# PEER ranking: one pass of sixteen compare-and-multiply operations for both keys, and first row fetches at down tile 12 in place of 17

## The chip, the cores and the metric

The kernel runs on one core of a Trainium2 chip. Its time is the device time of one execution in microseconds (us). The kernel before was timed three times: 3165.57, 3166.25 and 3171.68 us, so the median is 3166.25 us.

Five engines work side by side, each on its own in-order list of instructions, and meet at semaphores: TensorE (PE, matrix products), VectorE (DVE), ScalarE (ACT), GpSimd (POOL) and SyncE (SP, which issues most DMAs). POOL issues the indirect DMAs that fetch rows by index.

## The reference, cut to what matters

A trunk of two layers over 512 tokens of width 1024: layer 0 is attention and then PEER, layer 1 is a gated MLP and then PEER. The change lies in PEER, which stands in both layers. For each token, PEER has 8 heads; each head scores 128 keys twice, takes the best 16 of each, forms sums of pairs, and takes the best 16 pairs:

```
s1, i1 = lax.top_k(sc[:, :, 0], 16)
s2, i2 = lax.top_k(sc[:, :, 1], 16)
top, ci = lax.top_k((s1[..., :, None] + s2[..., None, :]).reshape(...), 16)
e1 = take_along_axis(i1, ci // 16);  e2 = take_along_axis(i2, ci % 16)
idx = e1 * 128 + e2
hid = gelu(einsum('td,thkd->thk', xb, expert_down[idx]))
out = einsum('thk,thkd->td', softmax(top) * hid, expert_up[idx])
```

The step that the change rewrites is the lookup of e1 and e2: from the place of each chosen pair to the two key numbers.

## The kernel before, in words

The tokens lie in four groups of 128 (`tt` 0 to 3). The kernel treats them in two ways. For the 128 tokens of group 0 it fetches the chosen rows of the expert tables by index, 128 "down" rows and 128 "up" rows per token; one indirect DMA brings one row for each of the 128 tokens. For the 384 tokens of the other groups it computes all 16384 experts densely, as products with the whole tables, and multiplies by a gate that is zero for experts not chosen.

One PEER layer on PE runs through 16 query tiles (`PQ`), 128 down tiles (`PDOWN`, tile number `h`) and 128 up tiles. A dense tile is 24 products (`columns_step`, lines 278 to 280), from a weight tile of 512 KB that SP loads into a ring of four (`raw_ring`), ACT casts to a high part (line 239) and POOL subtracts to a low part `weights_lo` (line 245). Both splits run two tiles ahead: in step `h` ACT and POOL prepare tile `h+2`.

DVE does the routing. `route(tt, between)` finds the top 16 of each key (lines 1410 to 1426), the pair sums (1432, 1434), the top 16 pairs (1438 to 1454), the two places in each pair (1458 to 1469), and then the lookup, once per key: a comparison of 2048 places with 0..15 (`L1472`), a product with the key numbers (`L1474`), and a sum over 16 (`L1476`). `link` makes DVE wait for its own instruction. `between` is a point at which DVE does some of the row products ("dots", line 1397), each of which needs one fetched row. `route(0)` runs first and gives the expert numbers of the fetched rows (lines 1488 and 1489, semaphore `experts`); then come `route(1)` to `route(3)` with 17 points each, over which 60 dots are spread.

POOL's list has in step `h` the split of tile `h+2` and then the row fetches (`gather_down(k)`, line 1248) that `GATHER_DOWN_AT` puts at `h`. Fetch 0 waits for `experts`; fetch `k` of 6 and above waits for dot `k-6`, as six buffers go round. Fetches 0 to 5 stand at tiles 17, 17, 18, 18, 19, 19; later ones stand three tiles behind `dot_tile`, which spreads 60 dots from tile 19 over 51 tiles.

After route 3 DVE shifts the scores (line 1494), ACT takes the exponential (line 1200, in its list at down tile 69), and DVE normalises (lines 1497 to 1502). PE waits for this behind down tile 70 (`TURN_TILE`): there it transposes the expert numbers and gates of the three dense groups (line 1339, "the turn" below). From tile 73 on, 48 units of gates follow (lines 1325, 1194, 1183, 1514, 1515), with 60 more dots.

Of the kernel before, what the change touches and what calls it, by code (L numbers as in the profile page):

```python
# [21 lines left out]
BF16 = mybir.dt.bfloat16  # L22
ALU = mybir.AluOpType
ACT = mybir.ActivationFunctionType
AX = mybir.AxisListType

P = 128
# [16 lines left out]
PH = 8  # L44
KEYS = 128
TOPK = 16
# [30 lines left out]
DOWN_RING, UP_RING = 6, 7  # L77
# [36 lines left out]
def build(nc, weight_tiles, down0, down1, up0, up1, x_t, gains, key_t, masks, consts, lam_in, ws_t, b_sp, out_t):  # L114
# [4 lines left out]
    with ExitStack() as ctx:  # L119
# [14 lines left out]
        arena = sb("arena", [P, 16384])  # L134
        side = sb("side", [P, 2048])
# [5 lines left out]
        ident, ones, block_ones, iota = cst[:, 0, :], cst[:, 1, :], cst[:, 2, :], cst[:, 3, :]  # L141
# [854 lines left out]
        e1 = arena[:, 8192:8704].rearrange("p (t k) -> p t k", t=TT)  # L996
        e2 = arena[:, 8704:9216].rearrange("p (t k) -> p t k", t=TT)
# [6 lines left out]
        tif = side[:, 512:640].bitcast(BF16).rearrange("p (s k) -> p s k", s=2 * PH)  # L1004
# [1 line left out]
        ca = side[:, 896:1024].bitcast(U32)  # L1006
        cb = side[:, 1024:1152].bitcast(U32)
        caf_flat, cbf_flat = side[:, 1152:1280], side[:, 1280:1408]
        caf_half, cbf_half = side[:, 640:704].bitcast(BF16), side[:, 704:768].bitcast(BF16)
        caf = caf_half.rearrange("p (h k) -> p h k", h=PH)  # L1010
        cbf = cbf_half.rearrange("p (h k) -> p h k", h=PH)
        ranks = side[:, 1952:1960].bitcast(BF16)
        deep_f, index_f = side[:, 256:384], side[:, 384:512]
        gsum = side[:, 1408:1440].rearrange("p (t h) -> p t h", t=TT)
        experts_f = side[:, 1440:1568]
# [6 lines left out]
        oph_flat, opl_flat = (a.rearrange("p b c t -> p (b c t)") for a in (oph, opl))  # L1022
        oh1 = oph_flat[:, 0:2048].rearrange("p (b t i) -> p b t i", b=2, i=KEYS)
        eq2 = oph_flat[:, 2048:4096].rearrange("p (b t i) -> p b t i", b=2, i=KEYS)
        picked = arena[:, 6144:7168].bitcast(BF16).rearrange("p (h k a) -> p h k a", h=PH, k=TOPK)
        oh2 = arena[:, 6144:8192].rearrange("p (b t i) -> p b t i", b=2, i=KEYS)
        up_hi = [oph_flat[:, o:o + DC * TD].rearrange("p (c t) -> p c t", t=TD) for o in (0, 4096)]
        up_lo = [opl_flat[:, o:o + DC * TD].rearrange("p (c t) -> p c t", t=TD) for o in (0, 4096)]
# [28 lines left out]
        ROUTE_DOTS, UNIT_DOTS, TAIL_DOTS = 60, 60, 8  # L1057
# [10 lines left out]
        def dot_tile(k):  # L1068

            if k < ROUTE_DOTS:  # L1070
                return 19 + k * 51 // ROUTE_DOTS
            k -= ROUTE_DOTS
            if k < UNIT_DOTS:
                return UNIT_TILE[k * UNITS // UNIT_DOTS]
            k -= UNIT_DOTS
            return UNIT_TILE[-1] + 1 + k

        def after_dot(k):

            return dot_tile(k) + (3 if k < ROUTE_DOTS else 1)  # L1080

        GATHER_DOWN_AT = [17 + k // 2 if k < DOWN_RING else after_dot(k - DOWN_RING) for k in range(P)]
        UP_ORDER = [6] + [(P - DOWN_RING + i) % DOWN_RING for i in range(DOWN_RING)]
        GATHER_UP_AT = [PDOWN - 4] + [dot_tile(P - DOWN_RING + i) + 1 for i in range(DOWN_RING)]
        GATHER_UP_AT += [PDOWN + RANK_TILE[j - UP_RING] + 1 for j in range(UP_RING, P)]
# [149 lines left out]
        def peer_pool(pool, layer):  # L1235
# [27 lines left out]
            for h in range(PDOWN + PUP):  # L1263
                ahead_lo(pool, n0 + PQ + h)
                for k in range(P):
                    if GATHER_DOWN_AT[k] == h:
                        gather_down(k)
# [94 lines left out]
        def peer_dve(dve, layer):  # L1362
            s, was, n0 = peer, WAS[layer], N_PEER[layer]
# [19 lines left out]
            def link(ins):  # L1383

                links[0] += 1
                ins.then_inc(s.dve, 1)
                dve.wait_ge(s.dve, links[0])
# [9 lines left out]
                dve.tensor_tensor_reduce(out=row, in0=row, in1=x_rows, scale=1.0, scalar=0.0, op0=ALU.mult, op1=ALU.add,  # L1397
                                         accum_out=hid_g[:, k:k + 1]).then_inc(s.dotted, 1)

            i16 = ranks[:, None, None, :].to_broadcast([P, PH, TOPK, TOPK])  # L1400

            def dot_until(n):

                while dots[0] < n:
                    dot()

            def route(tt, between):

                for hp in range(2 * PH):
                    last = dve.max(tv[:, hp, 0:8], score[:, tt, hp, :])  # L1410
                link(last)
                between()
                for hp in range(2 * PH):
                    last = dve.max_index(ti[:, hp, 0:8], tv[:, hp, 0:8], score[:, tt, hp, :])
                link(last)
                between()
                for hp in range(2 * PH):
                    last = dve.match_replace(score[:, tt, hp, :], tv[:, hp, 0:8], score[:, tt, hp, :], NEVER)
                link(last)
                between()  # L1420
                for hp in range(2 * PH):
                    last = dve.max(tv[:, hp, 8:16], score[:, tt, hp, :])
                link(last)
                between()
                for hp in range(2 * PH):
                    last = dve.max_index(ti[:, hp, 8:16], tv[:, hp, 8:16], score[:, tt, hp, :])
                link(last)
                between()
                dve.tensor_copy(tif, ti)

                first_keys = tv.rearrange("p (h two) k -> p h two k", two=2)
                dve.tensor_tensor(cand_wide, first_keys[:, :, 0, 0:WIDE, None].to_broadcast([P, PH, WIDE, TOPK]),
                                  first_keys[:, :, 1, None, :].to_broadcast([P, PH, WIDE, TOPK]), ALU.add)
                link(dve.tensor_tensor(cand_deep, first_keys[:, :, 0, WIDE:TOPK, None].to_broadcast([P, PH, TOPK - WIDE, DEEP]),
                                       first_keys[:, :, 1, None, 0:DEEP].to_broadcast([P, PH, TOPK - WIDE, DEEP]), ALU.add))
                ci3 = ci.rearrange("p (h k) -> p h k", h=PH)
                for h in range(PH):
                    last = dve.max(top[:, tt, h, 0:8], cand[:, h, :])
                link(last)
                between()  # L1440
                for h in range(PH):
                    last = dve.max_index(ci3[:, h, 0:8], top[:, tt, h, 0:8], cand[:, h, :])
                link(last)
                between()
                for h in range(PH):
                    last = dve.match_replace(cand[:, h, :], top[:, tt, h, 0:8], cand[:, h, :], NEVER)
                link(last)
                between()
                for h in range(PH):
                    last = dve.max(top[:, tt, h, 8:16], cand[:, h, :])  # L1450
                link(last)
                between()
                for h in range(PH):
                    last = dve.max_index(ci3[:, h, 8:16], top[:, tt, h, 8:16], cand[:, h, :])
                link(last)
                between()

                dve.tensor_scalar(ca, ci, 4, None, ALU.logical_shift_right)
                link(dve.tensor_scalar(cb, ci, 2, None, ALU.logical_shift_right))
                dve.tensor_copy(index_f, ci)  # L1460
                dve.tensor_copy(caf_flat, ca)
                link(dve.tensor_copy(deep_f, cb))
                between()
                link(dve.scalar_tensor_tensor(out=caf_flat, in0=deep_f, scalar=float(WIDE * TOPK // DEEP - WIDE), in1=caf_flat,
                                              op0=ALU.subtract, op1=ALU.max))
                link(dve.tensor_scalar(deep_f, caf_flat, float(DEEP), float(WIDE * (TOPK - DEEP)), ALU.mult, ALU.add))
                link(dve.scalar_tensor_tensor(out=deep_f, in0=caf_flat, scalar=float(TOPK), in1=deep_f, op0=ALU.mult, op1=ALU.min))
                dve.tensor_copy(caf_half, caf_flat)
                link(dve.tensor_tensor(cbf_half, index_f, deep_f, ALU.subtract))
                tif2 = tif.rearrange("p (h two) k -> p h two k", two=2)  # L1470
                for half, (rank, dst) in enumerate(((caf, e1), (cbf, e2))):
                    link(dve.tensor_tensor(picked, rank[:, :, :, None].to_broadcast([P, PH, TOPK, TOPK]), i16, ALU.is_equal))  # L1472
                    between()
                    link(dve.tensor_tensor(picked, picked, tif2[:, :, half, None, :].to_broadcast([P, PH, TOPK, TOPK]), ALU.mult))  # L1474
                    between()
                    link(dve.tensor_reduce(dst[:, tt, :].rearrange("p (h k) -> p h k", h=PH), picked, AX.X, ALU.add))  # L1476
                    between()

            points = [0]

            def route_dots():

                points[0] += 1
                dot_until(ROUTE_DOTS * points[0] // (3 * 17))

            link(dve.tensor_copy(ranks, iota[:, 0:TOPK]))
            route(0, lambda: None)
            link(dve.scalar_tensor_tensor(out=experts_f, in0=e1[:, 0, :], scalar=float(KEYS), in1=e2[:, 0, :], op0=ALU.mult, op1=ALU.add))
            dve.tensor_copy(experts, experts_f).then_inc(s.experts, 1)
            for tt in range(1, TT):  # L1490
                route(tt, route_dots)

            for tt in range(TT):
                last = dve.tensor_tensor(g_all[:, tt], top[:, tt], top[:, tt, :, 0:1].to_broadcast([P, PH, TOPK]), ALU.subtract)
# [6 lines left out]
            for tt in range(1, TT):  # L1501
                last = dve.tensor_tensor(g_all[:, tt], g_all[:, tt], gsum[:, tt, :, None].to_broadcast([P, PH, TOPK]), ALU.mult)
            last.then_inc(s.routed, 1)
            dve.wait_ge(s.turned, was["turned"] + 1)
            for q in range(3):
                last = dve.tensor_copy(columns_t[:, q, :], ps[:, 2 + q, 0:TD])
# [44 lines left out]
            for v in range(PUP):  # L1551
                g, k = v // 8, v % 8
# [345 lines left out]
```

## Time and profile before

| what | value |
|---|---|
| median of three runs | 3166.25 us |
| profiled execution: its own time | 3171.12 us |
| profiled execution: span | 3169.4 us |
| mean granted TensorE clock | 0.992 |
| PE busy | 98% of the span |
| DVE busy | 70% |
| POOL busy | 60% |
| ACT busy | 43% |

The busy share of an engine is an average over the whole span. In a row of the timeline stand the start (us from the span's start), the length (us), the engine, the line of the kernel, the operation, the tiles it writes and reads, the shapes, and how many instructions were merged; in brackets, how long the engine was idle before it and what released it. In a row of groups stand the count, the busy time in us, the mean of one in ns, and the idle time before them.

### The profile page before, as it was taken

Reading aid. Unit: us, or ns where it says so; the run is one execution under the profiler, and the core shown is the slowest. Engines: PE = TensorE matmul, PEld = TensorE weight load, DVE = VectorE, ACT = ScalarE, POOL = GpSimd, SP = SyncE. Lnnn points to the kernel's source line nnn. Section 1 sums busy time; section 2 is a strip of 40 time slices with the busy share of each in tenths; the row PEclk is TensorE's granted clock in tenths of the full one; section 3 lists DMA queues with packets and bytes.
Section 4 is the critical chain, followed back from the end, with each engine's and each line's share of the span. In section 5 each row is a group of like instructions: output and inputs, shape, how many; then the busy total and the mean of one; then the engine's idle time right before and its main releaser. Section 6 shows DMA issues by size and latency. Waiting matters only on the chain.

```text
span 3169.4 us, 46588 instructions
## 1 busy us (share of the span) xinstructions
PE 3109.2 (98%) x17852; PEld 2952.2 (93%) x17852; DVE 2234.0 (70%) x4043; ACT 1374.0 (43%) x2507; POOL 1901.3 (60%) x1072
## 2 busy tenths in 40 slices
PE   8998999999999999999999999999999999999999
PEld 6766899999999999999988888999999999999999
DVE  5455556997775699999842323779967747999996
ACT  4354323336886333333343332333378853333332
POOL 3322547996656666666454654589866666666663
PEclk9998999999999999999999999999999999999999
DMA  3211237998999899999633222388989998999994
GB/s 130 74 34 35 99 104 253 317 327 274 342 335 349 327 354 357 345 357 352 242 107 100 80 100 90 126 293 319 315 304 342 341 362 319 342 360 351 346 349 169
DMA packets 260509, 801.86 MB, mean 253 GB/s; under 512 B 24000, under 2 KB 73152, under 8 KB 260032
## 3 DMA queue, kind: packets, MB, share of 16 engines
q1 hardware_dynamic: 186560, 530.41, 47.7%
q0 software_dynamic: 73728, 268.47, 22.3%
q8 instruction: 142, 2.33, 0.3%
q14 instruction: 79, 0.65, 0.1%
HBM read 699.17 MB, written 99.61 MB: 252 GB/s over the span
## 4 chain that ended last, share of the span: by engine, by line
PE 60%; DVE 30%; issue 5%; ACT 4%; POOL 1%; DMA 1%; DVEq 0%; ACTq 0%; SPq 0%; POOLq 0%
PE banks L278 14%; PE banks L279 14%; PE banks L280 14%; DVE banks L1530 7%; DVE arena L1537 6%; PE banks L1325 5%; DVE weights_lo L245 3%; ACT operand_hi L1177 3%; DVE arena L1397 2%; PE banks L295 1%; PE banks L296 1%; PE banks L297 1%; DVE gathered_rows L1397 1%; DVE arena L1472 1%; PE banks L1290 1%
## 5 line engine op out<-in xcount | busy, mean ns | idle before, releaser
L245 POOL TENSOR_TENSOR weights_lo<-raw_ring,weights_hi 128x1024 fp32r<-128x1024 f32 x497 | 1213.0, 2441 | 869.6 <-ACT weights_hi L239 867.7
L278 PE MATMUL banks<-operand_hi,weights_hi 128*128 128x384 f32 (+1 forms) x4664 | 1608.4, 345 | 13.9 <-DVE operand_lo L1543 10.1
L279 PE MATMUL banks<-operand_lo,weights_hi 128*128 128x384 f32 (+1 forms) x4664 | 1593.0, 342 | 0.0
L280 PE MATMUL banks<-operand_hi,weights_lo 128*128 128x384 f32 (+1 forms) x4664 | 1592.9, 342 | 0.0
L278 PEld LDWEIGHTS banks<-operand_hi,weights_hi 128*128 128x128 f32 x4664 | 877.6, 188 | 42.8 <-DVE operand_lo L1543 13.7
L279 PEld LDWEIGHTS banks<-operand_lo,weights_hi 128*128 128x128 f32 x4664 | 877.8, 188 | 22.2 <-issue 1.4
L280 PEld LDWEIGHTS banks<-operand_hi,weights_lo 128*128 128x128 f32 x4664 | 877.2, 188 | 22.7
L239 ACT CAST weights_hi<-raw_ring 128x1024 fp32r<-128x1024 f32 x624 | 651.8, 1045 | 269.2 <-PE banks L280 218.0
L1177 ACT CAST operand_hi<-arena 128x384 fp32r<-128x384 f32 x256 | 130.6, 513 | 655.7 <-DVE arena L1537 649.7
L1215 ACT ACTIVATE arena<-banks 128x384 f32<-128x384 f32 x256 | 125.9, 492 | 545.7 <-PE banks L280 539.7
L1537 DVE TENSOR_TENSOR arena<-arena 128x384 f32<-128x384 f32 x256 | 320.5, 1256 | 2.5 <-DMA arena<-gate_scratch 2.5
L1260 POOL DMA_INDIRECT arena<-up,side x146 | 195.1, 1336 | 121.6 <-DVE banks L1530 110.7
L1183 ACT ACTIVATE arena<-operand_hi,side 128x128 f32<-128x128 f32 x768 | 235.3, 394 | 0.0
L1514 DVE TENSOR_TENSOR operand_hi<-banks,side 128x1024 fp32r<-128x1024 f32 x96 | 117.5, 1224 | 149.3 <-PE banks L1325 149.2
L1543 DVE TENSOR_TENSOR operand_lo<-arena,operand_hi 128x384 fp32r<-128x384 f32 x256 | 145.1, 569 | 100.9 <-ACT operand_hi L1177 89.6
L1325 PE MATMUL banks<-arena,operand_hi 128*128 128x128 f32 x1536 | 188.0, 276 | 1.6 <-ACT arena L1194 1.6
L1325 PEld LDWEIGHTS banks<-arena,operand_hi 128*128 128x128 f32 x1536 | 183.6, 192 | 4.2 <-issue 2.5
L1530 DVE SCALAR_TENSOR_TENSOR banks<-arena,side,banks 128x1024 f32<-128x1024 f32 x144 | 184.8, 1283 | 1.3
L1397 DVE CUSTOM_DVE_ANT_0 arena<-arena,banks 128x1024 f32<-128x1024 f32 x126 | 152.2, 1216 | 24.0 <-DMA arena<-down,side 22.2
L245 DVE TENSOR_TENSOR weights_lo<-raw_ring,weights_hi 128x1024 fp32r<-128x1024 f32 x127 | 155.0, 1220 | 6.1 <-ACT weights_hi L239 6.0
L1248 POOL DMA_INDIRECT arena<-down,side x126 | 131.0, 1040 | 24.6 <-issue 12.7
L1260 POOL DMA_INDIRECT gathered_rows<-up,side x74 | 97.5, 1318 | 64.7 <-DVE banks L1530 59.1
(202 smaller groups left out, 2861.9 us busy)
## 6 DMA issues: line engine op xcount, KB each, us to landing
raw_ring<-weight_tiles SPq DMA_DIRECT2D x624, 512.0 KB, 5.0
gate_scratch<-arena SPq DMA_DIRECT2D x24, 2048.0 KB, 14.4
arena<-gate_scratch SPq DMA_DIRECT2D x128, 384.0 KB, 8.7
hid_scratch<-arena SPq DMA_DIRECT2D x60, 768.0 KB, 7.2
arena<-hid_scratch SPq DMA_DIRECT2D x120, 384.0 KB, 6.6
arena<-up,side POOLq DMA_INDIRECT x146, 8.0
residual<-x_t SPq DMA_DIRECT2D x4, 512.0 KB, 7.9
arena<-key_t SPq DMA_DIRECT2D x2, 1024.0 KB, 4.8
```

The lines of the kernel that those rows point to most:

```text
L239: act.copy(wh[:, n % WRING, :], raw[:, n % RING, :]).then_inc(hi_split, 1)
L245: eng.tensor_tensor(wl[:, b, :], raw[:, n % RING, :], wh[:, b, :].bitcast(F32), ALU.subtract).then_inc(done, 1)
L278: pe.matmul(out, w_hi, x_hi[:, c, :], start=start and c == 0, stop=False)
L279: pe.matmul(out, w_hi, x_lo[:, c, :], start=False, stop=False)
L280: last = pe.matmul(out, w_lo, x_hi[:, c, :], start=False, stop=stop and c == DC - 1)
L1177: act.copy(up_hi[g % 2][:, j, :], hid_in[1 - g % 2][:, j, :]).then_inc(s.gated_hi, 1)
L1183: last = act.mul(oh2[:, u % 2, t, :], eq2[:, u % 2, t, :].bitcast(F32), columns_t[:, 2, 8 * u + t:8 * u + t + 1])
L1260: pool.indirect_dma_start(ring[UP_ORDER[j % UP_RING]], None, up_rows[layer], bass.IndirectOffsetOnAxis(ap=experts[:, j:j + 1], axis=0)).th ...
L1325: last = pe.matmul(out[:, t, :], oh1[:, b, tk, :].bitcast(F32), oh2[:, b, tk, :], start=t == 0, stop=True, skip_group_check=True)
L1397: dve.tensor_tensor_reduce(out=row, in0=row, in1=x_rows, scale=1.0, scalar=0.0, op0=ALU.mult, op1=ALU.add, accum_out=hid_g[:, k:k + 1]).th ...
L1530: dve.scalar_tensor_tensor(out=acc, in0=row, scalar=hid_g[:, j:j + 1], in1=acc, op0=ALU.mult, op1=ALU.add).then_inc(s.row_summed, 1)
L1537: dve.tensor_tensor(hid_in[b][:, j, :].rearrange("p (n t) -> p n t", n=GATE_BLOCKS), hid_in[b][:, j, :].rearrange("p (n t) -> p n t", n=GA ...
```

## The change

The lookup is rewritten and the first fetches move. Before, each key took one comparison over 128x2048, one product over 128x2048 and one sum, all linked. After, both keys' places lie interleaved in one buffer of 256 (`chosen`), and 16 operations, one for each rank `a`, compare all 256 places with `a` and multiply by the key number of rank `a`, in one instruction each (`scalar_tensor_tensor`); the result of one goes to every sixteenth element of `picked`. There is no link between the sixteen but for the last, and a point for dots behind every fourth. Then one sum per key, and one link and one point behind both. A group has 16 points in place of 17. A small cast of the ranks (line 1486) is gone.

The first six fetches stand at down tiles 12 to 14 in place of 17 to 19, and `dot_tile` counts from 14 in place of 19, which moves all 60 routing dots' fetches five tiles forward. `TURN_TILE`, the units and the rest keep their tiles.

```diff
-                return 19 + k * 51 // ROUTE_DOTS
+                return 14 + k * 51 // ROUTE_DOTS
...
-        GATHER_DOWN_AT = [17 + k // 2 if k < DOWN_RING else after_dot(k - DOWN_RING) for k in range(P)]
+        GATHER_DOWN_AT = [12 + k // 2 if k < DOWN_RING else after_dot(k - DOWN_RING) for k in range(P)]
...
-                dve.tensor_copy(caf_half, caf_flat)
-                link(dve.tensor_tensor(cbf_half, index_f, deep_f, ALU.subtract))
-                tif2 = tif.rearrange("p (h two) k -> p h two k", two=2)
-                for half, (rank, dst) in enumerate(((caf, e1), (cbf, e2))):
-                    link(dve.tensor_tensor(picked, rank[:, :, :, None].to_broadcast([P, PH, TOPK, TOPK]), i16, ALU.is_equal))
-                    between()
-                    link(dve.tensor_tensor(picked, picked, tif2[:, :, half, None, :].to_broadcast([P, PH, TOPK, TOPK]), ALU.mult))
-                    between()
-                    link(dve.tensor_reduce(dst[:, tt, :].rearrange("p (h k) -> p h k", h=PH), picked, AX.X, ALU.add))
-                    between()
+                dve.tensor_copy(caf_half, caf_flat.rearrange("p (h k) -> p h k", h=PH))
+                link(dve.tensor_tensor(cbf_half, index_f.rearrange("p (h k) -> p h k", h=PH), deep_f.rearrange("p (h k) -> p h k", h=PH),
+                                       ALU.subtract))
+                for a in range(TOPK):
+                    last = dve.scalar_tensor_tensor(out=picked[:, :, :, a], in0=chosen, scalar=float(a),
+                                                    in1=tif[:, :, a:a + 1].to_broadcast([P, 2 * PH, TOPK]),
+                                                    op0=ALU.is_equal, op1=ALU.mult)
+                    if a % 4 == 3:
+                        if a == TOPK - 1:
+                            link(last)
+                        between()
+                for q, dst in enumerate((e1, e2)):
+                    last = dve.tensor_reduce(dst[:, tt, :].rearrange("p (h k) -> p h k", h=PH), picked[:, q::2], AX.X, ALU.add)
+                link(last)
+                between()
...
-                dot_until(ROUTE_DOTS * points[0] // (3 * 17))
-
-            link(dve.tensor_copy(ranks, iota[:, 0:TOPK]))
+                dot_until(ROUTE_DOTS * points[0] // (3 * 16))
+
```

## Rows read from the trace of the kernel before

**Rows 1.** The page, part 1: busy time, share of the span, instructions.
```profile
PE 3109.2 (98%) x17852; PEld 2952.2 (93%) x17852; DVE 2234.0 (70%) x4043; ACT 1374.0 (43%) x2507; POOL 1901.3 (60%) x1072
```
**Rows 2.** Waits of PE, whole span: us in total, times, longest us.
```profile
PE banks L278 <- DVE operand_lo L1543: 10.1, 10, 1.2
...
PE banks L1339 <- DVE arena L1502: 5.3, 2, 2.6
```
**Rows 3.** Busy us by stretch, with granted clock (PEclk), DMA share, GB/s.
```profile
520.00:735.00 215.00, 213.82 (x1233) 213.20 (x1231) 210.40 (x742) 74.01 (x103) 193.66 (x111) 1.00 0.90 318
...
730.00:745.00 15.00, 12.38 (x66) 12.06 (x66) 12.83 (x25) 6.09 (x8) 10.47 (x8) 0.89 0.84 285
...
2290.00:2306.00 16.00, 13.36 (x80) 12.90 (x79) 13.84 (x27) 6.10 (x8) 12.07 (x9) 1.00 0.83 282
```
**Rows 4.** Timeline of PE: tiles 0, 70, turn, 71, first unit.
```profile
438.00 0.42 PE L278 MATMUL banks<-operand_hi,weights_hi 128*128 128x384 f32 x1
...
729.41 0.41 PE L278 MATMUL banks<-operand_hi,weights_hi 128*128 128x384 f32 x1
...
736.44 1.21 PE L1339 MATMUL banks<-constants,arena 128*128 128x128 f32 x9 [2.62 <-DVE arena L1502]
737.40 0.56 PE L278 MATMUL banks<-operand_hi,weights_hi 128*128 128x384 f32 x1
...
751.56 1.98 PE L1325 MATMUL banks<-arena,operand_hi 128*128 128x128 f32 x16
...
2298.19 1.20 PE L1339 MATMUL banks<-constants,arena 128*128 128x128 f32 x9 [2.64 <-DVE arena L1502]
...
2311.74 1.98 PE L1325 MATMUL banks<-arena,operand_hi 128*128 128x128 f32 x16
```
**Rows 5.** Timeline of DVE in layer 0's routing.
```profile
473.16 2.50 DVE L1469 TENSOR_TENSOR side<-side 128x128 bf16<-128x128 f32 x1
...
492.30 0.23 DVE L1489 CAST side<-side 128x128 uint32<-128x128 f32 x1
...
520.71 1.22 DVE L1397 CUSTOM_DVE_ANT_0 pair<-pair,banks 128x1024 f32<-128x1024 f32 x1 [25.09 <-DMA pair<-down,side]
...
578.43 4.32 DVE L1472 TENSOR_TENSOR arena<-side 128x2048 bf16<-128x2048 bf16 x1
...
732.79 0.89 DVE L1494 TENSOR_TENSOR arena<-arena 128x128 f32<-128x128 f32 x4
...
735.69 0.69 DVE L1502 TENSOR_TENSOR arena<-arena,side 128x128 f32<-128x128 f32 x3
```
**Rows 6.** Groups of DVE by form, 492 to 735 us, routes 1 to 3.
```profile
L1472 DVE TENSOR_TENSOR arena<-side 128x2048 bf16<-128x2048 bf16 x6 | 19.8, 3306 | 0.1
L1476 DVE TENSOR_REDUCE arena<-arena 128x128 f32<-128x2048 bf16 x6 | 13.7, 2280 | 0.0
...
L1474 DVE TENSOR_TENSOR arena<-arena,side 128x2048 bf16<-128x2048 bf16 x6 | 7.3, 1219 | 0.0
...
L1464 DVE SCALAR_TENSOR_TENSOR side<-side 128x128 f32<-128x128 f32 x3 | 2.7, 911 | 0.0
...
L1467 DVE SCALAR_TENSOR_TENSOR side<-side 128x128 f32<-128x128 f32 x3 | 0.9, 313 | 0.1
```
**Rows 7.** Timeline of ACT at down tile 69.
```profile
726.84 1.28 ACT L1200 ACT_TABLE_LOAD   x1
733.72 0.63 ACT L1200 ACTIVATE arena<-arena 128x512 f32<-128x512 f32 x1 [5.59 <-DVE arena L1494]
```
**Rows 8.** Timeline of POOL: splits of tiles 14 and 36, two fetches.
```profile
489.71 2.40 POOL L245 TENSOR_TENSOR weights_lo<-raw_ring,weights_hi 128x1024 fp32r<-128x1024 f32 x1 [1.49 <-ACT weights_hi L239]
...
513.08 1.09 POOL L1248 DMA_INDIRECT pair<-down,side  x1 [0.16 <-issue]
...
580.75 2.83 POOL L1248 DMA_INDIRECT gathered_rows<-down,side  x1 [0.16 <-issue]
...
584.84 2.57 POOL L245 TENSOR_TENSOR weights_lo<-raw_ring,weights_hi 128x1024 fp32r<-128x1024 f32 x1
```

More of the change, by code:

```diff
@@ L1008, in build @@
         caf_flat, cbf_flat = side[:, 1152:1280], side[:, 1280:1408]
[L1009 to L1012, printed above, removed]
+        chosen = side[:, 640:768].bitcast(BF16).rearrange("p (s k) -> p s k", k=TOPK)
+        caf_half, cbf_half = chosen[:, 0::2, :], chosen[:, 1::2, :]
         deep_f, index_f = side[:, 256:384], side[:, 384:512]
@@ L1024, in build @@
         eq2 = oph_flat[:, 2048:4096].rearrange("p (b t i) -> p b t i", b=2, i=KEYS)
-        picked = arena[:, 6144:7168].bitcast(BF16).rearrange("p (h k a) -> p h k a", h=PH, k=TOPK)
+        picked = arena[:, 6144:8192].bitcast(BF16).rearrange("p (s k a) -> p s k a", s=2 * PH, k=TOPK)
         oh2 = arena[:, 6144:8192].rearrange("p (b t i) -> p b t i", b=2, i=KEYS)
@@ L1398, in dot @@
                                          accum_out=hid_g[:, k:k + 1]).then_inc(s.dotted, 1)
-            i16 = ranks[:, None, None, :].to_broadcast([P, PH, TOPK, TOPK])
             def dot_until(n):
```

## The prediction

> **What bounds the kernel now.** I read the busy shares first: PE is at work for 98% of the span [rows 1], so only PE's idle time can be won, unless PE gets work more cheaply, which this change doesn't do. Next the waits of PE [rows 2]. The change touches one of them: at the turn behind down tile 70, line 1339 waits for DVE's line 1502 in both layers, 5.3 us in two waits. The larger sum, ten waits of about 1 us for line 1543, belongs to the up tiles, where the change has no instruction. Then the timeline of PE around the turn [rows 4]: 2.62 us idle ahead of the turn in layer 0 and 2.64 in layer 1. After the wait in layer 0 a product of tile 71 takes 0.56 us where one of tile 70 took 0.41, and the granted clock of 730 to 745 us is 0.89, so part of it ran at 1.2 GHz; in layer 1 the same stretch stays at 1.00, which is 2.4 GHz [rows 3]. From the turn to the first unit is 751.56 - 736.44 = 15.12 us in layer 0 and 2311.74 - 2298.19 = 13.55 us in layer 1 [rows 4]: the lower clock cost 1.57 us.
>
> Why is DVE late there? From 520 to 735 us it is busy 210.4 of 215 us [rows 3], so it sets the end of the routing itself. But just ahead of this it stood still for 25.09 us, waiting for the first fetched row [rows 5]: the expert numbers were ready at 492.30 + 0.23 = 492.53, and the fetch was issued at 513.08, at its place in POOL's list [rows 8], to be used at 520.71. The delay of the turn is thus 2.6 us at the end of a chain that held 25 us of waiting at its start.
>
> **The fetches, five tiles earlier.** Tiles 0 to 70 start at 438.00 and 729.41 [rows 4], so a tile is 291.41 / 70 = 4.163 us and five are 20.8 us. POOL's split in step 12 is the one at 489.71, which ends at 492.11 [rows 8]; the first fetch can go out at 513.08 - 20.8 = 492.3, if the expert numbers are there, and its row is used 7.6 us later, at 499.9. DVE's wait began at 520.71 - 25.09 = 495.62, so between the expert numbers and the wait it had 3.1 us of route 1 to do; it will still wait some 7 us, and the whole 20.8 us comes off the start of its chain. All 60 routing fetches go with it, at the same spacing, so POOL's and the DMA queues' load per tile in that stretch is what it was; SP's loads keep their steps. The unit stage keeps its tiles too, and loses nothing.
>
> **The lookup, off and on.** Routes 1 to 3 lose 19.8 us of line 1472, 7.3 of line 1474 and 13.7 of line 1476, 40.8 us in 18 instructions [rows 6]. They gain 48 compare-and-multiply operations of 256 elements and six sums. The sums are the same shape, 13.7 us. For the new operation the trace has no row. Four operations of 128 elements on two inputs take 0.89 us in a run (line 1494) and three take 0.69 (line 1502) [rows 5], so one more costs 0.20; 128 further elements at the 2280 / 2048 = 1.11 ns of line 1476 [rows 6] make 0.34 us. From below, 0.20 us is the end, if the element count cost nothing. From above, line 1464 is the same kind of instruction and averages 0.91 us where its twin, line 1467, averages 0.31 [rows 6]: it waits about 0.6 us, as operations of DVE and POOL on this stretch hold each other up. The fetch at 580.75 takes 2.83 us against 1.09 for the one at 513.08, under line 1472's 4.32 us from 578.43 [rows 5, 8]. I take 0.34 each, because four stand in a run without a wait, and one 0.6 us wait per run of four: 48 x 0.34 + 12 x 0.6 = 16.3 + 7.2 = 23.5 us. The sum is 23.5 + 13.7 = 37.2 against 40.8, so the rewriting alone gives DVE 3.6 us a layer (with 0.20 and no waits 17.5; with 0.91 each it costs 16.6).
>
> A write with a step of sixteen elements is new as well. The Trainium skill, page "SBUF — State Buffer", section "SBUF: two separate sides", says that an access which leaves a 16-byte line pays a penalty; no run here shows its size for VectorE. If it doubled the time per element, the estimate is 256 x 1.11 ns = 0.28 us more on each operation, or 13.6 us a layer, which would leave 8.2 of the 21.8 us that DVE has to spare at the turn (below).
>
> In route 0 the sixteen start where line 1469 ends, 473.16 + 2.50 = 475.66 [rows 5] (the cast that is gone buys nothing, as that line waits there for POOL anyway): 16 x 0.34 + 4 x 0.6 + 2 x 2.28 + about 0.9 for the two last steps is 13.3 us, (the last 0.9 for line 1489's 0.23 and one instruction like line 1464 or 1467), so the expert numbers come at 489.0, ahead of the 492.3 at which POOL wants them. With 0.91 us an operation they come at 495.7, and POOL, which is otherwise on time, stands 3.4 us. A split that starts on time ends at 492.11 for tile 14, which PE starts at 438.00 + 14 x 4.163 = 496.28: 4.2 us of spare, so even this is covered, less what the two fetches a tile in steps 12 to 14 need of it.
>
> **What is late next at the turn.** DVE reached line 1494 at 732.79 [rows 5]; it will at 732.8 - 20.8 - 3.6 = 708.4. Then ACT sets the end: its exponential stands in its list at tile 69, where its table load started at 726.84. The and the exponential take 1.28 + 0.63 us [rows 7], so it ends near 728.8 in place of 734.35. From there to PE's start were 736.44 - 734.35 = 2.1 us, so PE could start the turn at 730.9. It asks for it at 736.44 - 2.62 = 733.8. That is 2.9 us of spare for ACT, and for DVE 730.2 - 708.4 = 21.8 us (line 1494 has to start by 733.8 - 0.9 - 2.7). Behind the exponential in ACT's list stand the second table load, the gelu of tile 69 and the cast of tile 72; they leave earlier than before. Both waits go.
>
> **The sum.** 2.62 + 2.64 + 1.57 = 6.8 us from the profiled 3171.12 gives 3164.3. That execution is 4.9 us above the median of the runs shown, so on the median it is 3166.25 - 6.8 = 3159.4 us. The 1.57 us is what one wait of two cost in one execution: with none it is -5.3, with both -8.4, that is 3161.0 and 3157.9.
>
> **Rivals.**
>
> *The waits go, the clock gives nothing.* Where the runs before had no stretch of lower clock behind the turn, only 5.26 us are won: 3161.0. For it speaks that layer 1 shows none [rows 3]; against it, that layer 0 does, after a wait as long.
>
> *POOL becomes late.* Fetches and splits fill POOL for 193.7 of 215 us [rows 3], and the split of tile 36 ended at 584.84 + 2.57 = 587.41 [rows 8], just ahead of that tile's start at 438.00 + 36 x 4.163 = 587.87. DVE's operations hold POOL up: 2.28 us at once before, runs of up to 1.4 us now, 16 x 0.34 = 5.4 us a route in place of 2 x (2.28 + 1.22) = 7.0 [rows 6]. If the four runs fall on POOL at the wrong moments, PE waits for `weights_lo` by perhaps 0.5 to 1 us in each of six routes. That takes back 3 to 6 us: 3162.4 to 3165.4. Less holding speaks against it; the thin spare, for it.
>
> *The sixteen operations are slow: slower than before.* It is one mechanism: each of them waits for POOL's current instruction, not one in four. The spare of 21.8 us is used up at 0.45 us more on each of 48, that is 0.94 us per operation in all; at 1.00 us the turn waits as long as before. If each paid the 1.0 us by which line 1472's 3306 ns exceed the 2280 of line 1476, as many elements [rows 6], one would be 1.34 us, DVE 41 us later than I reckon, and PE would wait 41 - 21.8 = 19 us a layer: 3166 + 2 x 16.4 = 3199. POOL's 90% busy share speaks for it; against it, line 1467, close behind a like instruction, doesn't wait.
>
> *The change does not do what it says:* the first rows come as late as before, whatever the issue. Then only the 3.6 us of the lookup are won, and PE could start the turn at 736.44 - 3.6 = 732.8, still ahead of the 733.8 at which it asks. Only with operations slower than 0.49 + 1.0 / 48 = 0.51 us on average would part of the wait stay: between 3159.4 and 3166.2, say 3163. Nothing in the rows ties the 7.6 us from issue to use to the tile, so this is unlikely.
>
> **How the numbers follow.** Both waits gone with a clock gain, 3159.4: 0.54. Waits gone without it, 3161.0: 0.22. POOL late, 3162.4 to 3165.4: 0.12. Rows late, 3163: 0.04. Slow operations, above 3166: 0.08. The range goes from 3156.5, the two-clock case with 1.4 us of scatter, to 3166.0, which takes in all but the last case. 0.2% of 3166.25 is 6.3 us, about what a measurement of this kernel can tell from no change; the likeliest case lies only 0.5 us beyond it. So faster by more than that gets 0.50, within it 0.42, and slower 0.08.
>
> **What would show it.** In the waits of PE after: line 1339 without an entry, and the stretch behind the turn at clock 1.00 in both layers. In DVE's timeline: the first dot of layer 0 near 500 us with an idle time of 5 to 10 us ahead of it, and a wait of some 15 us or more ahead of the normalising, as ACT is now last. The sixteen operations at a mean below 0.6 us. Wrong would be: a wait at line 1339 above 1 us, a new wait of PE for `weights_lo`, or the sixteen above 0.94 us on average.

## The result: slower by 3.6%

The kernel after takes 3282.65 us (median of four runs, 3276.97 to 3284.36) against 3167.01 us before: a ratio of 1.0359, 95% interval 1.0347 to 1.0372. The forecast was 3159.4 us. The profiled execution took 3282.44 us, its span is 3280.7 us and its mean granted clock 0.983, against 3169.4 us and 0.992 before.

The waits of PE after, whole span (us in total, times, longest us), answer [rows 2]:

```profile
PE banks L278 <- POOL weights_lo L245: 90.0, 35, 10.6
...
PE banks L278 <- DVE operand_lo L1543: 10.2, 10, 1.2
...
PE banks L1337 <- DVE arena L1502: 0.3, 1, 0.3
```

The turn (now line 1337) no longer waits, as forecast: 0.3 us in place of 5.3. The up tiles' ten waits are what they were. But there are 35 waits for `weights_lo`, 90.0 us in all, where the kernel before has a single one:

```profile
PE banks L278 <- POOL weights_lo L245: 1.7, 1, 1.7
```

And PE is at work for longer on the same number of products; the page after, part 1, beside [rows 1]:

```profile
PE 3137.0 (96%) x17852; PEld 2970.4 (91%) x17852; DVE 2392.6 (73%) x4137; ACT 1374.6 (42%) x2507; POOL 1879.8 (57%) x1072
```

That is 3137.0 - 3109.2 = 27.8 us more, with the lower mean clock. The waits grew by 90.0 - 1.7 - 5.0 = 83.3 us. 83.3 + 27.8 = 111 us, which is what the spans differ by: these two are the loss.

Two groups of DVE after by form, whole span (count, busy us, mean ns, idle before), show where it begins; they answer [rows 6]:

```profile
L1468 DVE SCALAR_TENSOR_TENSOR arena<-side 128x256 bf16<-128x256 bf16 x128 | 203.4, 1887 | 0.3
L1476 DVE TENSOR_REDUCE arena<-arena 128x128 f32<-128x2048 bf16 x16 | 35.8, 2279 | 0.1
```

The sums cost 2.28 us, as before. The sixteen operations, reckoned at 0.49 us, take 203.4 / 128 = 1.59 us each (the mean of 1887 ns counts overlapping starts twice). A route's lookup is then 16 x 1.59 + 2 x 2.28 = 30.0 us, where the old one took 40.8 / 3 = 13.6.

Route 0 in the timeline of DVE after (start, length, engine, line, operation), beside [rows 5]:

```profile
472.57 25.33 DVE L1468 SCALAR_TENSOR_TENSOR arena<-side 128x256 bf16<-128x256 bf16 x16
497.93 4.48 DVE L1476 TENSOR_REDUCE arena<-arena 128x128 f32<-128x2048 bf16 x2
...
502.78 0.23 DVE L1489 CAST side<-side 128x128 uint32<-128x128 f32 x1
...
780.48 3.34 DVE L1494 TENSOR_TENSOR arena<-arena 128x128 f32<-128x128 f32 x4
```

POOL after, the last split on time and the first fetch, and one late fetch of route 2's stretch, beside [rows 8]:

```profile
486.60 2.40 POOL L245 TENSOR_TENSOR weights_lo<-raw_ring,weights_hi 128x1024 fp32r<-128x1024 f32 x1 [1.76 <-ACT weights_hi L239]
503.29 1.09 POOL L1246 DMA_INDIRECT pair<-down,side  x1 [14.28 <-DVE side L1489]
...
659.14 0.95 POOL L1246 DMA_INDIRECT arena<-down,side  x1 [6.28 <-DVE side L1395]
```

and PE ahead of and behind the first of them, beside [rows 4]:

```profile
497.03 0.33 PE L279 MATMUL banks<-operand_lo,weights_hi 128*128 128x384 f32 x1
...
508.14 0.66 PE L278 MATMUL banks<-operand_hi,weights_hi 128*128 128x384 f32 x1 [10.60 <-POOL weights_lo L245]
508.60 0.53 PE L279 MATMUL banks<-operand_lo,weights_hi 128*128 128x384 f32 x1
```

The expert numbers came at 503.0, POOL stood 14.28 us at its fetch with the next split behind it, and PE then stood 10.60 us and went on at the lower clock, 1.2 GHz: 0.53 us a product in place of 0.33, and a granted clock of 0.81 from 508 to 520 us. (This part of the execution lies 3.1 us earlier than in the profile before, as the split at 486.60 in place of 489.71 shows.) Later the fetches wait for dots, now line 1395. POOL's waits from 438 to 860 us have 26 of them, 69 us:

```profile
POOL arena L1246 <- DVE side L1395: 46.3, 16, 6.3
POOL gathered_rows L1246 <- DVE side L1395: 14.6, 6, 3.8
...
POOL pair L1246 <- DVE side L1395: 8.3, 4, 3.6
```

DVE reached line 1494 at 780.5, not at the forecast 708.4. In PE's own time the turn came no later than its tile; the delay had all been taken up before it, tile by tile, through POOL.

### The profile page after: what moved, and what is told of

Read it like the earlier page. It is cut to its first block, busy times and chain, and to the rows that moved or that the text cites. A ratio compares the mean times of both kernels' runs of the same rounds, so it can differ in the third digit from the quotient of the medians.

```text
span 3280.7 us, 46658 instructions
## 1 busy us (share of the span) xinstructions
PE 3137.0 (96%) x17852; PEld 2970.4 (91%) x17852; DVE 2392.6 (73%) x4137; ACT 1374.6 (42%) x2507; POOL 1879.8 (57%) x1072
## 4 chain that ended last, share of the span: by engine, by line
PE 55%; DVE 35%; issue 4%; ACT 4%; POOL 1%; DMA 1%; DVEq 0%; ACTq 0%; SPq 0%; POOLq 0%
PE banks L278 13%; PE banks L279 13%; PE banks L280 13%; DVE banks L1530 7%; DVE arena L1537 6%; DVE arena L1468 6%; PE banks L1323 5%; DVE weights_lo L245 3%; ACT operand_hi L1175 3%; DVE arena L1395 1%; PE banks L295 1%; PE banks L296 1%; PE banks L297 1%; DVE gathered_rows L1395 1%; PE banks L1288 1%
## 5 line engine op out<-in xcount | busy, mean ns | idle before, releaser
L1468 DVE SCALAR_TENSOR_TENSOR arena<-side 128x256 bf16<-128x256 bf16 x128 | 203.4, 1887 | 0.3
L1246 POOL DMA_INDIRECT arena<-down,side x126 | 123.4, 979 | 108.6 <-DVE side L1395 93.9
```

The lines of the kernel that those rows point to most:

```text
L1468: last = dve.scalar_tensor_tensor(out=picked[:, :, :, a], in0=chosen, scalar=float(a), in1=tif[:, :, a:a + 1].to_broadcast([P, 2 * PH, TOPK]),
```

## The experiments

The theory after the result had two parts: the new operation is dear by itself, through its write, and DVE's lateness reaches PE through POOL's list. The first rivals were that the operation only waits for GpSimd, and that the earlier fetches do the harm.

**1. Each form alone.** One line for each form, sixteen operations, for example:

```diff
+                last = dve.scalar_tensor_tensor(out=out_of(half, 16, a), in0=p3, scalar=float(a), in1=bcast(a), ...)   # line 70
...
+                last = dve.scalar_tensor_tensor(out=half[:, 256 * a:256 * a + 256]..., in0=p3, scalar=float(a), in1=bcast(a), ...)   # line 74
```

`out_of(half, 16, a)` is every sixteenth element from `a` on, as in the change; line 74 writes 256 elements side by side (dense). `bcast(a)` is one key number for each row of 16, broadcast.

> A kernel that only passes x through and runs each form of the new operation sixteen times, with GpSimd idle. Theory (the write step): 256 places written in bf16 at a step of 32 bytes cost 1.1 to 1.25 us a piece even alone, the same with a dense second input, and with dense writes (and the same broadcast input) 0.3 to 0.4 us. Rival (holding up by GpSimd): alone, the strided form takes 0.3 to 0.5 us like all others. Second rival (the broadcast second input or bf16 inputs): the dense write with broadcast input is as slow as the strided one.

The timeline of this kernel; the length is that of all sixteen. Lines 70 and 74 as above; 78 as 70 with a dense second input; 82, 86, 90 and 94 two-byte elements at steps of 1, 2, 4 and 8 elements; 106, 110 and 118 four-byte elements at steps of 2, 4 and 16; 126 as 118 from two-byte inputs; 130 a product of two tensors at step 16; 133 a copy of one tensor to the same places; 136 and 140 two sums that read side by side and at a step of 512 bytes; 149 ScalarE's copies to the places of line 70:

```profile
27.32 17.27 DVE L70 SCALAR_TENSOR_TENSOR half<-places,table 128x256 bf16<-128x256 bf16 x16
44.62 5.46 DVE L74 SCALAR_TENSOR_TENSOR half<-places,table 128x256 bf16<-128x256 bf16 x16
50.11 17.28 DVE L78 SCALAR_TENSOR_TENSOR half<-places,table 128x256 bf16<-128x256 bf16 x16
67.43 5.45 DVE L82 SCALAR_TENSOR_TENSOR half<-places,table 128x256 bf16<-128x256 bf16 x16
72.92 5.47 DVE L86 SCALAR_TENSOR_TENSOR half<-places,table 128x256 bf16<-128x256 bf16 x16
78.42 9.23 DVE L90 SCALAR_TENSOR_TENSOR half<-places,table 128x256 bf16<-128x256 bf16 x16
87.68 18.29 DVE L94 SCALAR_TENSOR_TENSOR half<-places,table 128x256 bf16<-128x256 bf16 x16
...
129.47 5.46 DVE L106 SCALAR_TENSOR_TENSOR full<-places_f,table_f 128x256 f32<-128x256 f32 x16
134.96 7.43 DVE L110 SCALAR_TENSOR_TENSOR full<-places_f,table_f 128x256 f32<-128x256 f32 x16
...
149.99 7.07 DVE L118 SCALAR_TENSOR_TENSOR full<-places_f,table_f 128x256 f32<-128x256 f32 x16
...
174.40 7.01 DVE L126 SCALAR_TENSOR_TENSOR full<-places,table 128x256 f32<-128x256 bf16 x16
181.45 17.28 DVE L130 TENSOR_TENSOR half<-places,table 128x256 bf16<-128x256 bf16 x16
198.76 8.90 DVE L133 COPY half<-places 128x256 bf16<-128x256 bf16 x16
207.69 4.48 DVE L136 TENSOR_REDUCE sums<-half 128x128 f32<-128x2048 bf16 x2
212.20 7.04 DVE L140 TENSOR_REDUCE sums<-half 128x128 f32<-128x2048 bf16 x2
219.28 17.30 ACT L149 COPY half<-places 128x256 bf16<-128x256 bf16 x16 [217.28 <-DVE sums L140]
```

Dense, one operation is 5.46 / 16 = 0.34 us, exactly the price that the prediction took from the rows of other operations. At the step that the change writes with, it is 17.27 / 16 = 1.08 us, and the broadcast input has no part in it (line 74 has it too, and line 78 does without it). The step in bytes is not enough to say it: two-byte elements at a step of 4 bytes are free, at 8 bytes 0.58 us, at 16 bytes 1.14; four-byte elements at 64 bytes cost only 0.44. For an operation with two inputs the write is to blame, a plain product included (line 130). But it is not the write alone: VectorE's copy, with one input, makes the same writes in 8.90 / 16 = 0.56 us (line 133). ScalarE's copies to these places take 1.08 us each; what they take side by side no run shows, and the nearest row is ScalarE's line 557 of the kernel before, twelve copies of 256 four-byte elements out of PSUM in 4.0 us. So of the 1.59 us measured in the kernel, 1.08 is there without any other engine.

**2. The new lookup, fetches left at tile 17.**

```diff
-                return 14 + k * 51 // ROUTE_DOTS
+                return 19 + k * 51 // ROUTE_DOTS
-        GATHER_DOWN_AT = [12 + k // 2 if ...
+        GATHER_DOWN_AT = [17 + k // 2 if ...
```

> The new lookup, fetches left at tile 17. Theory (DVE is late by 60 us a layer through the lookup, and POOL's list passes it on to PE): about as slow as the whole change, 3270 to 3300 us; no wait of POOL for the expert numbers, which at 503 us are ahead of 513; PE waits at the turn and for weights_lo. Rival (the early fetches are what stalls POOL): 3170 to 3190 us, with most of the loss gone.

3281.13 us, 1.0358 (1.0340 to 1.0375): as slow as both parts together. The waits of PE in this kernel:

```profile
PE banks L278 <- POOL weights_lo L245: 59.7, 29, 3.6
PE banks L1337 <- DVE arena L1502: 42.3, 2, 21.9
```

Here part of the lateness shows at the turn and part in POOL, 102 us together. Moving the fetches only moves the place where PE waits. The rival is out.

**3. The old lookup, fetches from tile 12.**

```diff
-                return 19 + k * 51 // ROUTE_DOTS
+                return 14 + k * 51 // ROUTE_DOTS
-        GATHER_DOWN_AT = [17 + k // 2 if ...
+        GATHER_DOWN_AT = [12 + k // 2 if ...
```

> The old lookup, fetches from tile 12. Theory: both waits at the turn go, 3158 to 3162 us, no wait of PE for weights_lo. Rival (fetches at tile 12 come before the expert numbers and hold POOL, or crowd it): PE waits for weights_lo, 3170 us or more.

3159.71 us, 0.9978 (0.9968 to 0.9987, ten runs). The waits of PE have no entry for the turn, and DVE's timeline shows what is late next:

```profile
722.58 0.69 DVE L1497 TENSOR_REDUCE side<-arena 128x32 f32<-128x512 f32 x1 [13.24 <-ACT arena L1200]
```

DVE now waits 13.24 us for ACT's exponential, where line 1497 waited 0.69 in the kernel before. This half of the prediction held, mechanism and size: the turn's 5.3 us and something for the clock (730 to 745 us now run at 1.00), 3167.37 - 3159.71 = 7.7 us against the kernel before as timed beside it, where 6.8 were forecast. One sign was off: the first dot waited 2.69 us for its row, not 5 to 10.

**4. The whole change, `picked` laid out by rank.** Each operation writes 256 places side by side; the sum reads at a step of 512 bytes.

```diff
-        picked = arena[:, 6144:8192].bitcast(BF16).rearrange("p (s k a) -> p s k a", s=2 * PH, k=TOPK)
+        picked = arena[:, 6144:8192].bitcast(BF16).rearrange("p (a s k) -> p s k a", s=2 * PH, k=TOPK)
```

> The whole change, but picked laid out by rank, so that each of the sixteen operations writes 256 places side by side and the sum reads at a step of 512 bytes. Theory (the write step): the operations fall to 0.34 to 0.6 us; if the sum stays at 2.3 us, 3157 to 3162 us; if the strided read makes the sum slow as well (4 times: 9 us), part of the loss stays, 3165 to 3190 us. Rival (not the write step): operations stay at 1.2 us or more and the time above 3250 us.

3212.60 us, 1.0128 (1.0106 to 1.0151): 70 us back, but more left than expected. Its two groups of DVE by form:

```profile
L1468 DVE SCALAR_TENSOR_TENSOR arena<-side 128x256 bf16<-128x256 bf16 x128 | 103.4, 871 | 0.3
L1476 DVE TENSOR_REDUCE arena<-arena 128x128 f32<-128x2048 bf16 x16 | 60.8, 3839 | 0.1
```

The operations take 103.4 / 128 = 0.81 us, not 0.34, and the sums pay for the step with 1.56 us each. A route is 6.9 us longer than with the old lookup (16 x 0.81 + 7.6 = 20.5 against 13.6). Routes 1 to 3 thus make DVE 21 us later a layer. That this should cost 3212.60 - 3159.71 = 53 us against the fetches alone, 26 us a layer, when the spare at the turn had been put at 21.8 us, was the new question.

**5. The whole change, `picked` in four-byte elements** in a buffer that is idle during the routes.

```diff
-        picked = arena[:, 6144:8192].bitcast(BF16).rearrange("p (s k a) -> p s k a", s=2 * PH, k=TOPK)
+        picked = opl_flat[:, 0:4096].rearrange("p (s k a) -> p s k a", s=2 * PH, k=TOPK)
...
+                    last = dve.tensor_reduce(..., picked[:, q::2].bitcast(F32), AX.X, ALU.add)
```

> The whole change with picked in four-byte elements in a buffer that is idle then, so the sixteen write at a step of 64 bytes and the sum reads side by side. Theory (two-byte writes at a far step are the price, not the step alone): a clean operation takes 0.44 us as in the run of single forms, the mean with waits for GpSimd 0.8 to 1.0 us, sums 2.3 us, DVE some 15 us a layer later than with the old lookup, 3160 to 3190 us. Rival (any far step): operations at 1.2 us or more, above 3250 us.

3204.24 us, 1.0114 (1.0092 to 1.0137): above the 3160 to 3190 expected. DVE's group:

```profile
L1468 DVE SCALAR_TENSOR_TENSOR operand_lo<-side 128x256 fp32r<-128x256 bf16 x128 | 124.1, 1096 | 0.3
```

124.1 / 128 = 0.97 us against 0.44 alone: 0.5 us more on average, put down to waits for GpSimd (runs 8 and 11 test this). The price of the two-byte write is 3282.65 - 3204.24 = 78 us of the loss; the rest is elsewhere.

**6 and 7. The new lookup in route 0 only, and in routes 1 to 3 only**, both with fetches from tile 12.

```diff
+                if tt == 0:          # run 6; tt > 0 in run 7
                     for a in range(TOPK):
                         last = dve.scalar_tensor_tensor(out=picked[:, :, :, a], ...)
...
+                else:
+                    (the old lookup)
```

> Fetches from tile 12, the new lookup in route 0 only, the old one in routes 1 to 3. Theory (two losses, late expert numbers and late dots): only the first is left, one wait of PE of 10 to 11 us a layer and some lower clock behind it, against 3160 for the fetches alone: 3180 to 3195 us. Rival (the loss is all in the late dots): 3158 to 3165 us.

> Fetches from tile 12, the old lookup in route 0, the new one in routes 1 to 3. Theory (late dots): no wait for the expert numbers, PE waits for weights_lo many times, 3240 to 3270 us; with the route 0 run the two losses add up to that of the whole change. Rival (late expert numbers put everything behind): 3160 to 3180 us.

3185.35 us, 1.0052 (1.0033 to 1.0071), and 3256.00 us, 1.0274 (1.0252 to 1.0295). The waits of PE in the first, layer 0's stretch:

```profile
PE banks L278 <- POOL weights_lo L245: 10.6, 1, 10.6
```

(10.4 us in one wait in layer 1), and in the second, whole span:

```profile
PE banks L278 <- POOL weights_lo L245: 73.1, 37, 3.6
```

Against the fetches alone the losses are 0.0074 and 0.0296; added to 0.9978 they give 1.0348, and the whole change has 1.0359. So there are two losses: late expert numbers, about 26 us, and late dots, about 96 us, and they add up.

**8. DVE beside a busy GpSimd.**

```diff
+            for t in range(40):
+                last = pool.tensor_tensor(wide[:, t % 4, :], xt[:, 0:1024], xt[:, 1024:2048], ALU.subtract)   # line 91
...
```

> A kernel that only passes x through: GpSimd does 40 subtractions of 1024 elements like the weight split in a row, DVE beside it sixteen dense operations, sixteen strided ones, four products of 2048 and four sums. If a run of DVE operations keeps GpSimd out once it is in, the sixteen dense ones take 5.5 us and one wait of up to 2.4 us, as the prediction took it. If GpSimd comes in between each two, they take 16 x (2.4 + 0.3) = 43 us. The sums should not wait.

Each subtraction waits for the one before. The timeline of this kernel: dense operations (line 75), strided (78), sums (84), and GpSimd:

```profile
27.53 37.60 DVE L75 SCALAR_TENSOR_TENSOR half<-places,table 128x256 bf16<-128x256 bf16 x16
27.57 107.84 POOL L91 TENSOR_TENSOR wide<-xt 128x1024 f32<-128x1024 f32 x40 [27.13 <-DVE sums L71]
65.17 45.73 DVE L78 SCALAR_TENSOR_TENSOR half<-places,table 128x256 bf16<-128x256 bf16 x16
...
123.58 2.46 DVE L84 TENSOR_REDUCE sums<-half 128x32 f32<-128x512 bf16 x4
```

The dense operations take 37.60 / 16 = 2.35 us each, near the 2.7 us of one in turn with a 2.4 us subtraction: a run of operations does not keep GpSimd out, and nearly each waits anew. The sums wait for nothing. The Trainium skill, page "SBUF — State Buffer", section "Who interferes with whom", says that a VectorE instruction with two inputs in SBUF contends with a GpSimd instruction that reads SBUF, and that this is an exclusive lock; this trace agrees, with 2.35 us against 0.34 alone.

**9 and 10. DVE made late without any of this.** Old lookup, fetches from tile 12, and further sums, which wait for nothing:

```diff
+                for _ in range(2 if tt else 0):      # 8 in run 10
+                    link(dve.tensor_reduce(e2[:, tt, :]..., picked, AX.X, ALU.add))
```

> The old lookup with fetches from tile 12, and in routes 1 to 3 two further sums of 2.28 us each, repeated with the same result: DVE is 13.7 us a layer later, without a strided write or an operation on two inputs. By the prediction's spare of 21.8 us at the turn this costs nothing: 3158 to 3162 us. Rival (POOL's list, which waits for dots at fixed tiles, is the tighter bound): PE waits for weights_lo, 3166 to 3190 us.

> The same with eight further sums, 54.7 us a layer, about what the new lookup adds to DVE in routes 1 to 3. Theory (only DVE's lateness counts): as slow as the new lookup in routes 1 to 3, 3230 to 3280 us, with waits of POOL for dots and of PE for weights_lo. Rival (the strided writes disturb something else): below 3200 us.

3177.63 us, 1.0036 (1.0023 to 1.0048), and 3268.31 us, 1.0310 (1.0293 to 1.0328). The waits of PE in run 9:

```profile
PE banks L278 <- POOL weights_lo L245: 15.5, 11, 2.0
```

and in run 10:

```profile
PE banks L278 <- POOL weights_lo L245: 72.4, 18, 17.7
PE banks L1339 <- DVE arena L1504: 15.5, 2, 7.7
```

13.7 us of lateness a layer cost (3177.63 - 3159.71) / 2 = 9.0 us a layer, of which the waits are (15.5 - 1.7) / 2 = 6.9: the schedule takes up 5 to 7 us, not 21.8, and the turn has no wait here. 54.7 us cost (3268.31 - 3159.71) / 2 = 54.3 us. 13 of them are not waits but PE's longer work at the lower clock (3127.1 us busy against 3101.1 in run 3), so that in all a microsecond of DVE in the routes is about a microsecond of PE. The new lookup in routes 1 to 3 (run 7) lies on the same line: DVE 3 x 16.4 = 49 us later and 48 us a layer lost. No strided write is needed for the loss.

**11 and 12. The key numbers in PSUM**, so that each operation has one input in SBUF; run 11 together with the four-byte `picked`, run 12 with the two-byte one of the change.

```diff
-        tif = side[:, 512:640].bitcast(BF16).rearrange("p (s k) -> p s k", s=2 * PH)
+        tif = ps[:, 4, 0:256].rearrange("p (s k) -> p s k", s=2 * PH)
```

> As the run with picked in four-byte elements, and the key numbers (tif) in an idle bank of PSUM, so that each of the sixteen has one input in SBUF. Theory (each operation on two SBUF inputs waits for GpSimd, about 0.5 us each): the mean falls to 0.45 to 0.55 us, DVE is no later than with the old lookup, and the time is that of the fetches alone, 3156 to 3163 us, with no wait of PE at the turn and none for weights_lo. Rival (the waits come from somewhere else, as the number of operations): 3190 us or more.

> The whole change with only the key numbers in PSUM, so the two-byte writes at a step of 32 bytes stay. Theory: 1.1 to 1.2 us an operation with no waits for GpSimd, 16 x 1.1 + 4.6 = 22 us a route against 13.6 with the old lookup, DVE 26 us a layer late, of which the schedule absorbs 4 to 5 (as the 14 us run shows): 3195 to 3210 us, and no or a short wait for the expert numbers. Rival (waits for GpSimd make up most of the 1.8 us): 3160 to 3175 us.

Run 11: 3157.98 us, 0.9962 (0.9945 to 0.9979); run 12: 3229.80 us, 1.0185 (1.0159 to 1.0210). The group of DVE in run 11:

```profile
L1468 DVE SCALAR_TENSOR_TENSOR operand_lo<-side,banks 128x256 fp32r<-128x256 bf16 x128 | 62.5, 619 | 0.3
```

and in run 12:

```profile
L1468 DVE SCALAR_TENSOR_TENSOR arena<-side,banks 128x256 bf16<-128x256 bf16 x128 | 146.6, 1445 | 0.3
```

In run 11 an operation takes 62.5 / 128 = 0.49 us, and a route's lookup 16 x 0.49 + 4.6 = 12.4 us, a little less than the old one's 13.6. PE waits neither at the turn nor for `weights_lo`, but for the 1.7 us of the kernel before; DVE waits 19.0 us for the exponential. This is the change with its operations at the price that was reckoned for them (0.49 us), and the fastest here, though its interval and that of the fetches alone overlap: as DVE already waits in run 3, a shorter lookup has nothing more to give. In run 12 the operation takes 1.15 us against 1.08 alone, so nearly all of the waits for GpSimd are gone and the write's price stays. Its time came out 20 us above what I expected, since I had counted DVE's lateness alone: beside PE's 46.0 us of waits for `weights_lo` stands a lower clock (mean 0.987 against 0.995 in run 3), with which PE was busy for 3129.0 - 3101.1 = 28 us more.

## Why the prediction was wrong, by its steps

*The wait at the turn goes with earlier fetches:* right. Run 3 gave 3159.71 us where 3159.4 was forecast (so close by chance, as its ten runs go from 3155.27 to 3165.12), and the next to be late is ACT's exponential, as the prediction had it.

*The price of the new operation, 0.34 us clean:* the first step that failed. The row work was right for a dense operation (0.341 us), but the operation's write at a step of sixteen two-byte elements was treated as a remark, with 0.28 us more as its estimate. It is 0.74 us more. The Trainium skill's rule in the page "SBUF — State Buffer", section "SBUF: two separate sides", that leaving a 16-byte line costs, pointed at the right place. Run 1 agrees for four-byte elements (0.34 us at a step of 8 bytes, 0.46 at 16) and not for two-byte ones, which pay at 8 bytes already (0.58). Taking the two-byte far write away alone (run 5) gives back 78 us, and 72 us where the waits for GpSimd are gone too (run 12 to run 11).

*One wait of 0.6 us for GpSimd in each run of four:* wrong. With no link between them the four still meet GpSimd one by one (run 8): about 0.5 us on each of the sixteen on average in runs 4 and 5, and 0.05 once one input is in PSUM (run 11). From run 5 to run 11 that is 46 us, and 53 from the whole change to run 12. The row that was taken as evidence against it, line 1467 close behind 1464 [rows 6], was three instructions at moments when GpSimd had just finished a split: in the trace before the splits end at 567.00, 637.72 and 708.57, and line 1467 starts at 567.11, 638.16 and 709.02.

*The spare of 21.8 us:* the step that turned a dear operation into 115 us. It was reckoned at the turn, where DVE has to be done. But POOL's list holds row fetches that wait for dots, and the weight split of a coming tile stands behind them; there the spare is 5 to 7 us a layer (run 9). The prediction saw POOL full and the split of tile 36 only 0.5 us ahead of its tile [rows 8], and priced it as a rival of 3 to 6 us by DVE's holding of POOL, not by DVE's lateness. The slow rival itself was right in kind (an operation above 0.94 us makes the kernel slower) and had 0.08; its mechanism, a wait of each operation for POOL, is 0.5 of the 1.59 us, its 3199 us left out the write, and its place was wrong, as it went through the turn.

*The expert numbers at 489.0, at worst 495.7, ahead of POOL or nearly:* they came at 503.0, in an execution that lies 3.1 us earlier there, and this alone is about 26 us (run 6). The sixteen took 25.33 us of it, where 16 x 0.34 + 4 x 0.6 = 7.8 were reckoned.

What stays open is why 256 two-byte elements at a far step take about 1.1 us in an operation of VectorE with two inputs and in a copy of ScalarE, but 0.56 us in a copy of VectorE; the runs give the price by step, size of element and form, not its cause.

## What to carry to other kernels

Price an operation by its output's step and element size too, not only by its element count: a row for the same operation with a dense output says nothing of a strided one, and each of sixteen small operations can wait for another engine anew. When an engine is made later, look for the first in-order list that waits for it and for what stands behind the waiting instruction; the spare is there, not at the stage's last meeting point. Two changes made together should be forecast apart: here one alone was worth 0.2%, and the other alone cost 3.6%.

## What the runs showed of the hardware that was not expected

In a VectorE operation with two inputs, two-byte elements written at a step of 4, 8, 16 and 32 bytes cost 0.34, 0.58, 1.14 and 1.08 us for 256, against 0.34 dense; four-byte elements at a step of 64 bytes 0.44 us. To the same places, 32 bytes apart, VectorE's copy takes 0.56 us and ScalarE's 1.08. A sum that reads two-byte elements at a step of 512 bytes takes 3.5 us in place of 2.24. And sixteen VectorE operations issued without a wait between them let a GpSimd instruction in between nearly each two: 37.60 us for sixteen in place of 5.46.
